# PEER queries in plain fp32 from the raw weights, with the first V slots under the split weights

## The diff under test

The query weights are no longer split: PE multiplies the raw parts with the tokens in fp32. The tokens are normalised and scaled by the gain on DVE in rows (`xn`), which the dot products need too, transposed by PE and copied by ACT to `z_query`. The first query product is made for block 0's 128 tokens alone; the second block's tokens are turned before the first score. The numbering of the V slots is rotated by four, so that slots 0 to 3 lie over `w_high` and `w_low` and 4 to 7 over `raw`. ACT frees the first four right after the second block's squares, the others after the last query part's copy. The next layer's first weights wait for rows 12 to 15 of the last head instead of rows 8 to 11.

```diff
-        zT_low = sb("zT_low", [P, KD, SEQ], F32R)
+        with ExitStack() as early:
+            zT_low = early.enter_context(nc.sbuf_tensor("zT_low", [P, KD, SEQ], F32R))
+        z_query = sb("z_query", [P, KD, SEQ])
...
-        vslot = [vring[:, k, :] for k in range(VSLOTS)]
+        vslot = [vring[:, (k + VSLOTS // 2) % VSLOTS, :] for k in range(VSLOTS)]
...
@@ sync
-                            row = TOPK - VSLOTS + m * PART // D
+                            row = TOPK - VSLOTS // 2 + m * PART // D
...
-                    load_part(m % RAW, L * PARTS + Q_AT + m, wq[:, 4 * q:4 * q + 4, t * WCOLS:(t + 1) * WCOLS])
+                    if m < RAW:
+                        sp.wait_ge(low_done, (L + 1) * PARTS + m + 1)
+                    else:
+                        sp.wait_ge(query_part_used, L * Q_PARTS + m - RAW + 1)
+                    sp.dma_start(raw[:, m % RAW, :].rearrange("p (k c) -> p k c", c=WCOLS),
+                                 wq[:, 4 * q:4 * q + 4, t * WCOLS:(t + 1) * WCOLS]).then_inc(raw_in[m % RAW], 16)
@@ gpsimd
                 for j in range(LAG):
-                    if j < RAW:
-                        low_half(j, (L + 1) * PARTS - RAW + j)
                     gather_u(L, 0, 0, j)
@@ tensor
-                transposes(2 * L + 1)
+                def turn_tokens(b):
+                    for kk in range(QUARTERS):
+                        pe.wait_ge(xn_ready, QUARTERS * (BLOCKS * L + b) + kk + 1)
+                        for k in range(4):
+                            last = nc.tensor.transpose(ps[:, 4 * b + kk, k * P:(k + 1) * P],
+                                                       xn[:, b, (4 * kk + k) * P:(4 * kk + k + 1) * P], ident[:, :])
+                        last.then_inc(z_turned, 1)
+
+                def query_part(o, slot, q, c, ts, start, stop):
+                    for k in range(4):
+                        last = mm(o, raw[:, slot, k * WCOLS + c * P:k * WCOLS + (c + 1) * P],
+                                  z_query[:, 4 * q + k, ts], start=start and k == 0, stop=stop and k == 3)
+                    return last
...
-                for c, bank in ((0, 0), (1, 7)):
-                        ...
-                            last = three_passes(ps[:, bank, 0:SEQ], (high[:, k, cs], low[:, k, cs]),
-                                                (zT_high[:, kz, :], zT_low[:, kz, :]),
+                turn_tokens(0)
+                for q in range(QUARTERS):
+                    pe.wait_ge(z_copied, BLOCKS * QUARTERS * L + q + 1)
+                    pe.wait_ge(raw_in[q], raw_round + 16)
+                    last = query_part(ps[:, 0, 0:P], q, q, 0, first_block, q == 0, q == QUARTERS - 1)
+                last.then_inc(first_query, 1)
+                turn_tokens(1)
+                pe.wait_ge(first_copied, L + 1)
+                mm(ps[:, 0, SEL:2 * SEL], qT[:, 0, 0:P], subT[:, 0, :], start=True, stop=True)\
+                    .then_inc(first_scored, 1)
+                pe.wait_ge(z_copied, BLOCKS * QUARTERS * (L + 1))
+                for q in range(QUARTERS):
+                    query_part(ps[:, 7, 0:P], q, q, 0, second_block, q == 0, False)
+                    query_part(ps[:, 7, P:P + SEQ], q, q, 1, all_tokens, False, q == QUARTERS - 1)\
+                        .then_inc(query_part_used, 1)
+                for t in range(1, 4):
                     for q in range(QUARTERS):
+                        slot = (t * QUARTERS + q) % RAW
+                        ...
+                        for c in range(2):
+                            last = query_part(ps[:, t, c * SEQ:(c + 1) * SEQ], slot, q, c, all_tokens, ...)
+                        last.then_inc(query_part_used, 1)
@@ scalar
                     norm_root(2 * L + 1, b)
-                norm_rows(2 * L + 1, ROWS_FFN + KD * L)
+                a(freed_by_act[:, 2 * L:2 * L + 1], eps_col[:, :], ACT.Copy).then_inc(v_free, VSLOTS // 2)
+
+                def query_tokens(b):
+                    for kk in range(QUARTERS):
+                        act.wait_ge(z_turned, QUARTERS * (BLOCKS * L + b) + kk + 1)
+                        a(z_query[:, 4 * kk:4 * kk + 4, b * P:(b + 1) * P],
+                          ps[:, 4 * b + kk, :].rearrange("p (k t) -> p k t", k=4), ACT.Copy).then_inc(z_copied, 1)
...
+                query_tokens(0)
+                act.wait_ge(first_query, L + 1)
+                a(qT[:, 0, 0:P], ps[:, 0, 0:P], ACT.Copy).then_inc(first_copied, 1)
+                query_tokens(1)
+                act.wait_ge(first_scored, L + 1)
...
+                a(freed_by_act[:, 2 * L + 1:2 * L + 2], eps_col[:, :], ACT.Copy).then_inc(v_free, VSLOTS // 2)
...
                 xn_to_psum(0)
-                a(freed_by_act[:, L:L + 1], eps_col[:, :], ACT.Copy).then_inc(v_free, VSLOTS)
@@ vector
-                norm_rows(2 * L + 1, ROWS_FFN + KD * L)
...
                 def scaled(b):
-                    v.scalar_tensor_tensor(xn[:, b, :], h[:, b, :], rstd[:, b:b + 1], gB[:, :],
-                                           ALU.mult, ALU.mult).then_inc(xn_ready, 1)
+                    norm_scale(2 * L + 1, b)
+                    for kk in range(QUARTERS):
+                        s = slice(kk * BANK, (kk + 1) * BANK)
+                        v.scalar_tensor_tensor(xn[:, b, s], h[:, b, s], rstd[:, b:b + 1], gB[:, s],
+                                               ALU.mult, ALU.mult).then_inc(xn_ready, 1)
...
                 scaled(0)
+                scaled(1)
                 for part in range(11):
                     routing(0, 0, part)
-                scaled(1)
```

More of the change, by code:

```diff
@@ L41 @@
 IN_GROUPS, OUT_GROUPS, Q_GROUPS = 16, 8, 4
-GROUPS = IN_GROUPS + OUT_GROUPS + Q_GROUPS
-PARTS = GROUPS * QUARTERS
+SPLIT_GROUPS = IN_GROUPS + OUT_GROUPS
+PARTS = SPLIT_GROUPS * QUARTERS
+Q_PARTS = Q_GROUPS * QUARTERS
+ROUNDS = (PARTS + Q_PARTS) // RAW
 BANKS = IN_GROUPS + Q_GROUPS
@@ L149, in two_layers @@
         token = sb("token", [P, 4 + LAYERS])
-        freed_by_act = sb("freed_by_act", [P, LAYERS])
+        freed_by_act = sb("freed_by_act", [P, 2 * LAYERS])
         table = sb("table", [P, 1])
@@ L174, in two_layers @@
         xn_ready = sem("xn_ready")
+        z_turned = sem("z_turned")
+        z_copied = sem("z_copied")
+        query_part_used = sem("query_part_used")
         params_turned = sem("params_turned")
@@ L231, in two_layers @@
         CONSTANTS = 9
-        Q_AT = PARTS - Q_GROUPS * QUARTERS
         ROW_ORDER = (((0, 0), (CH, CH)), ((CH, 0), (0, CH)))
@@ L347, in _ @@
                     t, q = divmod(m, QUARTERS)
-                    load_part(m % RAW, L * PARTS + Q_AT + m, wq[:, 4 * q:4 * q + 4, t * WCOLS:(t + 1) * WCOLS])
-            sp.wait_ge(xn_ready, BLOCKS * LAYERS)
+                    if m < RAW:
[4 more added lines that the diff above has]
+                                 wq[:, 4 * q:4 * q + 4, t * WCOLS:(t + 1) * WCOLS]).then_inc(raw_in[m % RAW], 16)
+            sp.wait_ge(xn_ready, BLOCKS * QUARTERS * LAYERS)
             sp.dma_start(gB[:, :], final_norm_g.rearrange("(a c) -> a c", a=1).to_broadcast([P, D]))\
@@ L391, in low_halves @@
                                         pattern=[[0, HEADS], [-1, P]], channel_multiplier=1).then_inc(sgu_masked, 1)
-                with pool.Fori(1, PARTS // RAW - 1) as i:
+                with pool.Fori(1, PARTS // RAW) as i:
                     for m in range(RAW):
@@ L462, in _, with transposes @@
             mm = nc.tensor.matmul
-            def transposes(m):
+            def transposes(L):
                 for b in range(BLOCKS):
-                    pe.wait_ge(scale_ready, BLOCKS * m + b + 1)
+                    pe.wait_ge(scale_ready, BLOCKS * L + b + 1)
                     for k in range(KD):
@@ L488, in channel_bank @@
                     if norm is not None:
-                        pe.wait_ge(zT_split, norm * KD // 2 + 2 * (q + 1))
+                        pe.wait_ge(zT_split, norm * (KD // 2) + 2 * (q + 1))
                     for c in range(WCOLS // P):
@@ L513, in _ @@
                     pe.wait_ge(cols_ready, 3)
-                transposes(2 * L)
+                transposes(L)
                 pe.wait_ge(tile_out, BANKS * L + 1)
-                channel_bank(0, RAW + L * PARTS, norm=2 * L)
+                channel_bank(0, RAW + L * PARTS, norm=L)
                 pe.wait_ge(keys_in, 16 * (L + 1))
@@ L617, in _, with score @@
                         last.then_inc(pair_free, 1)
-                pe.wait_ge(h_mixed, 8 * (L + 1))
-                transposes(2 * L + 1)
-                def score(b, t, heads=2):
+                def turn_tokens(b):
[10 more added lines that the diff above has]
+                    return last
+                def score(b, t):
                     pe.wait_ge(tile_out, 4 + BANKS * L + IN_GROUPS + t + 1)
-                    for hd in range(2 * t + 2 - heads, 2 * t + 2):
+                    for hd in range(2 * t, 2 * t + 2):
                         o = ps[:, 4 * (1 - b) + t, (hd % 2) * SEL:(hd % 2 + 1) * SEL]
```

(68 more changed lines are left out.)

## The program it belongs to

```python
def peer_ffn(xn, w_q, subkeys, u_tab, v_tab):
    xt = xn.reshape(t, d)
    q = (xt @ w_q).reshape(t, PEER_HEADS, 2, PEER_DKH)             # 8 heads x 128
    scores = jnp.einsum('thpk,hpnk->thpn', q, subkeys)             # 2 x 128 keys
    s_top, i_top = lax.top_k(scores, PEER_TOPK)                    # 16 of each half
    cand_s = s_top[:, :, 0, :, None] + s_top[:, :, 1, None, :]
    f_s, f_pos = lax.top_k(cand_s.reshape(t, PEER_HEADS, kk), PEER_TOPK)
    ...
    uc = jnp.take(u_tab, ic, axis=0)                               # 16 experts a head and token
    act = gc * jax.nn.gelu(jnp.einsum('cd,ced->ce', xc, uc), approximate=False)
    vc = jnp.take(v_tab, ic, axis=0)
    return jnp.einsum('ce,ced->cd', act, vc)

for layer in range(DEPTH):
    z = rms_norm(h, mix_norm_g[layer])
    ...                                                            # mixer: w_in, pooling/conv/gating, w_out
    h = h + mix
    h = h + peer_ffn(rms_norm(h, ffn_norm_g[layer]), peer_w_q[layer], ...)
```

## The kernel as it stood

| | before |
|---|---|
| median of 3 runs | 3359.98 us (3359.69 to 3360.87) |
| the profiled execution's own time | 3363.71 us |
| its span | 3362.0 us |
| PE busy | 2550.0 us (76%) |
| DVE busy | 1849.6 us (55%) |
| POOL busy | 1560.0 us (46%) |
| ACT busy | 632.3 us (19%) |
| HBM read | 1200.29 MB, 358 GB/s over the span |
| indirect gathers | 1073.81 MB, 77.2% of 16 engines' span |
| chain that ended last | DMA 56%, PE 24%, issue 9%, DVE 6%, POOL 3% |

### Its profile

The page is one execution under the profiler, slowest core; times in us unless marked ns, Lnnn a source line. Parts: engine busy times, 40 slices in busy tenths (PEclk is TensorE's granted clock), DMA queues, the critical chain, the costliest instruction groups (busy, mean ns, idle before and its releaser), DMA issues.

```text
span 3362.0 us, 30088 instructions
## 1 busy us (share of the span) xinstructions
PE 2550.0 (76%) x9083; PEld 1478.4 (44%) x9083; DVE 1849.6 (55%) x2800; ACT 632.3 (19%) x1169; POOL 1560.0 (46%) x1262
## 2 busy tenths in 40 slices
PE   8999666667777777777699996666677777777775
PEld 8988522233333333333399785222333333333332
DVE  6151665555555555555477316655555555555555
ACT  4434210011101000000154442100011010000001
POOL 7876733333344333333288568333333443333332
PEclk9999888888888888888899898888888888888888
DMA  7644799999999999999965347999999999999998
GB/s 236 184 164 151 255 379 421 422 422 422 422 422 422 421 422 422 422 422 422 359 202 174 123 155 258 383 421 422 422 422 422 422 422 421 422 422 422 421 422 328
DMA packets 249471, 1203.39 MB, mean 358 GB/s; under 512 B 24389, under 2 KB 108725, under 8 KB 117686
## 3 DMA queue, kind: packets, MB, share of 16 engines
q0 software_dynamic: 147456, 1073.81, 77.2%
q1 hardware_dynamic: 101942, 128.66, 12.1%
HBM read 1200.29 MB, written 2.10 MB: 358 GB/s over the span
## 4 chain that ended last, share of the span: by engine, by line
DMA 56%; PE 24%; issue 9%; DVE 6%; POOL 3%; ACT 1%; POOLq 0%; DVEq 0%; ACTq 0%; SPq 0%
DMA proj<-in_peer_u,experts 55%; PE ps L680 6%; PE ps L477 5%; PE ps L478 5%; PE ps L479 5%; DVE proj L1247 2%; POOL w_low L380 1%; POOL proj L401 1%; PE ps L471 1%; DMA vring<-in_peer_v,experts 1%; POOL vring L417 1%; DVE proj L1049 1%; DVE proj L1046 0%; PE ps L627 0%; PE ps L592 0%
## 5 line engine op out<-in xcount | busy, mean ns | idle before, releaser
L680 PE MATMUL ps<-vring,scratch 128*128 128x512 f32 x3968 | 1788.2, 613 | 734.7 <-ACT scratch L889 708.5
L680 PEld LDWEIGHTS ps<-vring,scratch 128*128 128x128 f32 x3968 | 776.0, 197 | 1746.8 <-issue 1700.4
L1247 DVE CUSTOM_DVE_ANT_0 proj<-proj,ps 128x2048 f32<-128x2048 f32 x448 | 1025.1, 2288 | 893.6 <-DMA proj<-in_peer_u,experts 892.6
L401 POOL DMA_INDIRECT proj<-in_peer_u,experts x512 | 510.2, 997 | 1111.6 <-DVE dots L1247 888.2
L417 POOL DMA_INDIRECT vring<-in_peer_v,experts x512 | 492.3, 962 | 459.8 <-PE ps L680 300.2
L380 POOL TENSOR_TENSOR w_low<-raw,w_high 128x1024 fp32r<-128x1024 f32 x224 | 553.2, 2473 | 205.0 <-ACT w_high L731 204.0
L477 PE MATMUL ps<-zT_high,w_high 128*128 128x256 f32 x1152 | 334.9, 291 | 21.4 <-POOL w_low L380 21.4
L478 PE MATMUL ps<-zT_low,w_high 128*128 128x256 f32 x1152 | 330.8, 287 | 0.0
L479 PE MATMUL ps<-zT_high,w_low 128*128 128x256 f32 x1152 | 330.4, 287 | 0.0
L731 ACT ACTIVATE w_high<-raw 128x1024 fp32r<-128x1024 f32 x224 | 237.8, 1063 | 374.2 <-PE ps L479 374.2
L477 PEld LDWEIGHTS ps<-zT_high,w_high 128*128 128x128 f32 x1152 | 226.1, 196 | 24.6 <-POOL w_low L380 20.1
(11 more groups left out here) (159 smaller groups left out, 1303.6 us busy)
## 6 DMA issues: line engine op xcount, KB each, us to landing
raw<-in_ev_w_in SPq DMA_DIRECT2D x64, 512.0 KB, 3.7
raw<-in_od_w_in SPq DMA_DIRECT2D x64, 512.0 KB, 3.7
raw<-in_ev_w_out SPq DMA_DIRECT2D x32, 512.0 KB, 4.3
raw<-in_peer_w_q SPq DMA_DIRECT2D x32, 512.0 KB, 3.4
raw<-in_od_w_out SPq DMA_DIRECT2D x32, 512.0 KB, 3.6
proj<-in_peer_u,experts POOLq DMA_INDIRECT x512, 16.7
vring<-in_peer_v,experts POOLq DMA_INDIRECT x512, 17.9
h<-in_x SPq DMA_DIRECT2D x2, 1024.0 KB, 5.9
```

The source lines that it names most:

```text
L401: g.indirect_dma_start(out=uslot[j % USLOTS], out_offset=None, in_=peer_u.rearrange("l e d -> (l e) d"), in_offset=bass.IndirectOffsetOnAx ...
L680: last = mm(ps[:, 4 * b + q, :], diag[:, j, :], vslot[j % VSLOTS][:, q * BANK:(q + 1) * BANK], start=False, stop=False)
L1247: v.tensor_tensor_reduce(out=slot, in0=slot, in1=tokens, scale=1.0, scalar=0.0, op0=ALU.mult, op1=ALU.add, accum_out=dots[:, j:j + 1]).the ...
```

## Expected

The gathers were taken to bound the kernel through the DMA: from 349 us, 60 us of gathers and 5 us of query weights give 414, 416 with latency, against 440; 24 us a layer, 48 in all, so 3312 us, range 3296 to 3330.

## Measured

Change in run time: -0.72%.

| | before | after |
|---|---|---|
| median | 3360.02 us (3359.69 to 3360.87, 4 runs) | 3336.94 us (3334.87 to 3337.77, 4 runs) |
| span of the profiled execution | 3362.0 us | 3334.7 us |
| PE, DVE, POOL, ACT busy | 2550.0, 1849.6, 1560.0, 632.3 us | 2560.5, 1816.5, 1461.6, 596.6 us |
| packets that fetched instructions of the second kind (q14) | 33 | 51 |

The ratio is 0.9928 (95% interval 0.9913 to 0.9943): faster by 23.1 us where 48 had been forecast, and outside the range of 3296 to 3330.

What follows compares the result with a forecast made beforehand.

Steps and rivals of the forecast that it cites:

- 24 us a layer: Start of each layer's gather stream: head 1's first U row at 416 us against 440, 48 us in all.
- the list of head 0: Before layer 0's gathers: listing stays near 347 us, the shorter first query roughly paying for the second block's turning.
- the sum: From 349 us: 24 gathers (60 us) and query weights (5 us) on the DMA give 414, 416 with latency.
- The queries and scores: Layer 0's query stage: queries and scores end at about 395 us instead of 398.6.
- the second four V slots: Layer 0's query stage: the other four V slots come free near 388 us.
- the 0.47 that was reckoned: Query products on PE: a 256-column plain fp32 product costs about 0.47 us, 60 us for 128.
- nothing is paced by PE: Query part: plain fp32 makes PE slower per product, 60 us for 128, but nothing is paced by it.
- the fear of half the clock: Query part: TensorE at half clock, products 120 us instead of 60, time 3400 us; chance of slower 0.05.
- Loading the next layer's first weights late: Last head of a layer: loading after rows 12 to 15 rather than 8 to 11 gives back about 1 us.

## Review

### Why the prediction missed

The change was forecast to make the kernel 48 us faster, 24 in each layer, within 3296 to 3330 us; it made it 23.1 us faster (3360.02 to 3336.94 us).

**The main cause of the shortfall is that DVE waits for its own instructions.** The step that failed: the forecast took it that once the gather stream of a layer had started earlier, all that follows would move along unchanged, and put at nothing what moving DVE's instructions would cost. The lead over the kernel before fell from 20.8 to 11.8 us within layer 0's stream, and from 35.3 to 25.8 within layer 1's. The changed code has 12 DVE instructions fewer in each layer, so that all later ones sit at other addresses, and two of the four gather loops on DVE (285 instructions an iteration) then stopped at each jump back for 5.8 to 6.1 us and again for 1.6 to 2.9 us. In a stream that fills the DMA at 422 GB/s, DVE's dots free the slots into which the gathers go; such a stop starves the queue, and no later slack made it good. Three further runs and the trace show it:

- with 12 empty instructions put back in each layer the changed kernel took 3315.04 us instead of 3336.94, and the waits were gone;
- with 256 instead of 12 it took 3335.61 us, as with none;
- the kernel before, with 244 empty instructions in each layer, took 3377.06 us instead of 3361.51 and had the waits;
- in the changed kernel three instruction packets of 8192 bytes, 5.0 to 5.3 us apart, stand at each of the four stops, and DVE goes on about 2 us after the first starts.

So the position of the loops decides, not the code that was changed. The Trainium skill, "Runtime: NRT & Kernel Launch", section "Instruction fetch mechanics", says that an engine's instruction store is refilled in blocks of 16 KiB, 256 instructions, that it holds two such blocks on most engines, and that a taken branch to a target outside them forces a DMA fetch before execution goes on. The trace agrees that a jump back can force such a fetch: DVE stood 6.09 us for one. It doesn't bear out that the place in a block of 256 decides. Counted from DVE's first instruction and modulo 256, the loops that stop begin at 50 and 188, those that don't at 0, 18, 74, 200, 244 and 250, and no single stretch holds the first two alone; modulo 128 it is 50 and 60 against 0, 18, 72, 74, 116 and 122. A packet holds 128 instructions (512 more instructions brought four packets more), so this fits the measurements, but it was not tested. Each packet itself takes 0.33 us; that it stands behind the gathers for the rest of the 6 us is my reading and was not tried.

**The gain where the change acts came out near its size, in part by luck.** 24 us a layer were expected; head 1's first U row came 20.7 us earlier in layer 0, and in layer 1 21.7 us more than the lead with which the query stage began there (35.3 against 13.6). With the instruction waits gone the kernel was 46.5 us faster (3361.51 to 3315.04), against 48.

**Two steps inside it missed, and nearly cancelled.** First, the list of head 0 was expected to stay near 347 us. The row had been misread: a gather that starts at 350.91 after standing idle for 4.00 us was released by a list made at 350.45, not at 346.9. The list then moved to 339.42, 11 us earlier. The first score was copied 6.7 us sooner (335.34 to 328.60); that this comes from a first query for half of the tokens, and from no rows to split first, is read from the order of the work and not tested. And routing took 10.4 us instead of 14.7, as POOL was no longer making low halves beside it: two DVE conversions of 128 x 16 (a tensor_scalar and a cast) that took 2.33 us each beside POOL's low halves now took 0.17, which is the whole difference. The Trainium skill, "SBUF — State Buffer", section "SBUF: two separate sides", says that POOL and some DVE instructions (those in a two-port mode or with two inputs in SBUF) take a shared pair of ports as an exclusive lock for the length of a whole instruction; the trace agrees in that the 2.33 us are about one low half, which took 2.40. The two conversions, of the kernel before and then of the kernel after:

```profile
339.44 2.33 DVE L1181 TENSOR_SCALAR topf<-topi 128x16 f32<-128x16 uint32 x1
341.81 2.33 DVE L1182 CAST topf<-topi 128x16 f32<-128x16 uint32 x1
```

```profile
332.73 0.17 DVE L1206 TENSOR_SCALAR topf<-topi 128x16 f32<-128x16 uint32 x1
332.94 0.17 DVE L1207 CAST topf<-topi 128x16 f32<-128x16 uint32 x1
```

Second, the sum took the DMA as what binds until head 1's first U row, 69 us after head 0's list; it took 79.9 us (339.42 to 419.29), and the DMA did not bind at its end. The queries and scores were expected to end at 395 us and the second four V slots to come free at 388; they did at 404.0 and 397.6, because the last 512 KB of query weights, requested at 353.4, landed at 391.9 among the gathers. DVE's last dot of head 0 ended at 404.3, but ACT, late with the scores, made the gelu behind it only at 408.15; then came the routing of head 1, and from 408 to 419 us the DMA moved only 165 GB/s. With those weights loaded ahead of the gathers the kernel took 3325.36 us, 11.6 less than the changed kernel.

**Plain fp32 on PE cost about what was reckoned, but something did wait for it.** A group of 32 products of 256 columns took 13.8 us where nothing held it up (with the weights loaded early, ACT's copies of the queries stand at 353.00, 366.81 and 380.62 us), so 0.43 us each, against the 0.47 that was reckoned. That nothing is paced by PE then did not hold: the last weights go into memory that PE's products free, and were requested only when these had read it, at 353.4 us; that is how they came to stand among the gathers. The granted clock stood at 1.00 of full speed from 326 to 353 us and at 0.88 from 353 to 397, where PE twice stood idle for weights; with the weights loaded early it was 1.00 from 353 to 381 too. So the fear of half the clock all through the queries did not come true.

**Loading the next layer's first weights late** was put at 1 us. Layer 1's first PE work began 2.83 us after layer 0's last addition began in both kernels (1669.82 to 1672.65 and 1657.35 to 1660.18), and its first product with weights 8.76 us after that in both, so it cost nothing that shows there.

**What brings the gain:** with all eight V slots freed late, and the 12 instructions in, the kernel took 3333.40 us. So the reworked queries bring about 29 of the 46.5 us and the early V slots about 18.

### What to carry to other kernels

When a loop's stream is bound by one resource, a change anywhere ahead of it can cost or gain time in the loop by moving its instructions: look for idle time with no releaser at the jumps back and for a rise in instruction packets (33 to 51 here), and try a few empty instructions before blaming the change. Read "idle before" from the start of the instruction backwards to who released it, and look that instruction's own time up before building a sum on it. A load that must land early goes ahead of a flood of gathers, not into it.

### What the runs showed of the hardware

- A DVE loop of 285 instructions stops 5.8 to 6.1 us and then 1.6 to 2.9 us at a jump back, or not at all, as its start shifts by 12 or 24 instructions; four such pairs cost 21.9 us in one kernel and 15.6 in another.
- The second gather loop of the changed kernel fetched five packets of instructions, 8192 bytes each, in its second iteration, from 1217 to 1381 us; the same loop of the kernel before fetched none in its second and third (1238 to 1556 us).
- A load of 512 KB took 38.5 us in the midst of indirect gathers, while the DMA moved 414 GB/s, against a median of 4.4 us over all parts of the query weights.
- A DVE conversion of 128 x 16 took 2.33 us beside POOL's elementwise work and 0.17 us without it. DVE's dot of 128 x 2048, mostly 2.29 us, took 3.06, 4.61 and 5.04 us at three places among POOL's low halves and gathers in the kernel before.
